# fp32r products with a four-column table for the rows and weights of the expert slots

**Trace summary.** One profiled execution on the slowest core, in us unless ns is written; L12 is line 12 of the kernel. 1 busy time (PEld: TensorE's weight loads), 2 busy tenths in 40 slices (PEclk: granted clock), 3 DMA queues, 4 the chain that ended last, 5 costly groups with the idle time before them and its releaser, 6 DMA issues.

```text
span 1518.1 us, 19375 instructions
## 1 busy us (share of the span) xinstructions
PE 1469.3 (97%) x6716; PEld 1210.5 (80%) x6716; DVE 1216.1 (80%) x995; ACT 1004.1 (66%) x825; POOL 190.7 (13%) x182
## 2 busy tenths in 40 slices
PE   6999899999999889999999999999999999999996
PEld 5887688887887678888888888888888888888885
DVE  5798554447788678888888888888888888888887
ACT  4775443334685447777777777777777777777774
POOL 2790100001592000000000000000000000000000
PEclk9999999999999989999999999999999999999999
DMA  9555465545554469999999999999999999999993
GB/s 354 194 178 167 154 205 185 191 167 180 194 194 140 172 245 371 378 362 391 388 340 396 392 362 375 391 369 366 390 373 365 392 370 362 395 382 350 386 374 139
DMA packets 192570, 458.47 MB, mean 302 GB/s; under 512 B 7472, under 2 KB 9568, under 8 KB 192528
## 3 DMA queue, kind: packets, MB, share of 16 engines
q1 hardware_dynamic: 188720, 445.15, 81.0%
q0 software_dynamic: 3808, 12.77, 2.8%
HBM read 450.02 MB, written 7.86 MB: 302 GB/s over the span
## 4 chain that ended last, share of the span: by engine, by line
PE 89%; DVE 6%; ACT 4%; issue 1%; DMA 0%; ACTq 0%; SPq 0%; DVEq 0%
PE ps L1248 28%; PE ps L1250 28%; PE ps L1249 28%; DVE w_lo L799 2%; PE ps L1426 2%; ACT w_hi L515 2%; DVE h L820 1%; PE ps L1300 1%; DVE newton L814 1%; ACT h L523 1%; DMA gain<-in_l_norm 0%; ACT actT_hi L530 0%; PE ps L1506 0%; PE ps L1516 0%; ACT b_tok L737 0%
## 5 line engine op out<-in xcount | busy, mean ns | idle before, releaser
L799 DVE TENSOR_TENSOR w_lo<-raw,w_hi 128x2048 fp32r<-128x2048 f32 x419 | 961.7, 2306 | 242.7 <-ACT w_hi L515 240.6
L515 ACT ACTIVATE w_hi<-raw 128x2048 fp32r<-128x2048 f32 x421 | 805.9, 1916 | 267.6 <-PE ps L1250 266.0
L1248 PE MATMUL ps<-w_hi,actT_hi 128*128 128x512 f32 (+1 forms) x1440 | 567.1, 394 | 10.8 <-DVE w_lo L799 8.0
L1250 PE MATMUL ps<-w_hi,actT_lo 128*128 128x512 f32 (+1 forms) x1440 | 559.3, 388 | 0.0
L1249 PE MATMUL ps<-w_lo,actT_hi 128*128 128x512 f32 (+1 forms) x1440 | 558.4, 388 | 0.0
L1248 PEld LDWEIGHTS ps<-w_hi,actT_hi 128*128 128x128 f32 x1440 | 271.3, 188 | 68.9 <-DVE w_lo L799 9.7
L1250 PEld LDWEIGHTS ps<-w_hi,actT_lo 128*128 128x128 f32 x1440 | 271.0, 188 | 56.4
L1249 PEld LDWEIGHTS ps<-w_lo,actT_hi 128*128 128x128 f32 x1440 | 271.6, 189 | 52.8
L1248 PE MATMUL ps<-w_hi,branch_hi 128*128 128x512 f32 x600 | 236.3, 394 | 2.7 <-DVE w_lo L799 1.5
L1250 PE MATMUL ps<-w_hi,branch_lo 128*128 128x512 f32 x600 | 234.1, 390 | 0.0
L1249 PE MATMUL ps<-w_lo,branch_hi 128*128 128x512 f32 x600 | 233.8, 390 | 0.0
(11 more groups left out here) (166 smaller groups left out, 489.0 us busy)
## 6 DMA issues: line engine op xcount, KB each, us to landing
raw<-in_l_moe_w SPq DMA_DIRECT2D x336, 1024.0 KB, 7.3
raw<-in_l_w_in SPq DMA_DIRECT2D x36, 1024.0 KB, 5.2
raw<-in_l_ffn_w SPq DMA_DIRECT2D x33, 1024.0 KB, 5.0
raw<-in_l_w_o SPq DMA_DIRECT2D x8, 1024.0 KB, 4.9
raw<-in_l_w_b SPq DMA_DIRECT2D x4, 1024.0 KB, 4.9
raw<-in_l_w_a SPq DMA_DIRECT2D x4, 1024.0 KB, 4.8
gain<-in_l_norm POOLq DMA_DIRECT2D x3, 512.0 KB, 4.8
sum_rows<-x POOLq DMA_DIRECT2D x3, 512.0 KB, 6.3
```

The source lines that it names most:

```text
L515: nc.scalar.activation(w_hi[u.split][:, :], raw[u.raw][:, :], ACT.Copy).then_inc(unit_hi, 1)
L799: nc.vector.tensor_tensor(w_lo[u.split][:, :], raw[u.raw][:, :], w_hi[u.split][:, :], ALU.subtract).then_inc(unit_lo, 1)
L1248: mm(dst, act_hi, wh, start=start, stop=False)
L1250: return mm(dst, act_lo, wh, start=False, stop=stop)
```

**Starting point.**

| what | value |
|---|---|
| time, median of 3 runs | 1521.48 us (1518.24 to 1521.51) |
| the profiled execution: its time, its span | 1519.95 us, 1518.1 us |
| PE (TensorE products) busy | 1469.3 us, 97% |
| DVE (VectorE) busy | 1216.1 us, 80% |
| ACT (ScalarE) busy | 1004.1 us, 66% |
| chain that ended last, by engine | PE 89%, DVE 6%, ACT 4%, issue 1% |
| slots' products, PE L1524 | 32 records, median 251 ns; first at 544.2 us, last at 1293.6 us |

**Reference program.**

```python
def swiglu(h, w1, w3, w2):
    return (jax.nn.silu(h @ w1) * (h @ w3)) @ w2          # w1, w3: 1024 x 3584, w2: 3584 x 1024

def moe_ffn(h, router, we1, we3, we2):
    logits = (h @ router).astype(jnp.float32)
    top_vals, top_idx = lax.top_k(logits, TOP_K)           # TOP_K = 2 of 8 experts
    top_w = jax.nn.softmax(top_vals, axis=-1)
    combine = jnp.sum(jax.nn.one_hot(top_idx, N_EXPERTS) * top_w[..., None], axis=-2)
    out = jnp.zeros_like(h)
    for e in range(N_EXPERTS):
        out = out + combine[..., e:e + 1] * swiglu(h, we1[e], we3[e], we2[e])
    return out
...
for layer in range(DEPTH):                                 # DEPTH = 2
    x = x + token_mixer(rmsnorm(x, norm1[layer]), ...)
    h = rmsnorm(x, norm2[layer])
    x = x + (swiglu(h, ...) if layer % 2 == 0 else moe_ffn(h, ...))
return rmsnorm(x, final_norm)
```

**Patch.** The row and weight columns move to a table of their own, `learnt`, in fp32r, with four columns per expert and token tile: row, the weight rounded to fp32r, the remainder, and the remainder again. `sel` is written as fp32r, and read as fp32 where it is gathered with or transposed. The slots' products are fp32r with four columns in place of fp32 with two. VectorE does two more instructions in `slots_of`, one more copy in each `select`, and a sum over two columns in place of a copy in `slots`.

```diff
-        route = sb("route", [E, 4 * TT])
+        route = sb("route", [E, 2 * TT])
+        learnt = sb("learnt", [E, TT, 4], F32R)
...
-        cur = sb("cur", [4 * TT])
+        cur = sb("cur", [2 * TT])
+        cur_learnt = sb("cur_learnt", [TT, 4], F32R)
...
-        sel = sb("sel", [TT, P])
+        sel = sb("sel", [TT, P], F32R)
...
-                parts = route[:, :, 2 * TT:4 * TT].rearrange("p e (t a) -> p e t a", a=2)
-                done(v.tensor_tensor(parts[:, :, :, 0], token_of[:, :].rearrange("p (a t) -> p a t", a=1).to_broadcast([P, E, TT]),
+                weight = route[:, :, TT:2 * TT]
+                done(v.tensor_tensor(learnt[:, :, :, 0], token_of[:, :].rearrange("p (a t) -> p a t", a=1).to_broadcast([P, E, TT]),
                                      route[:, :, 0:TT], ALU.subtract))
-                done(v.tensor_copy(parts[:, :, :, 1], route[:, :, TT:2 * TT]))
+                done(v.tensor_copy(learnt[:, :, :, 1], weight))
+                done(v.tensor_tensor(learnt[:, :, :, 2], weight, learnt[:, :, :, 1], ALU.subtract))
+                done(v.tensor_copy(learnt[:, :, :, 3], learnt[:, :, :, 2]))
...
                 nc.vector.tensor_copy(cur[:, :].rearrange("p (a n) -> p a n", a=1),
                                       route[:, bass.ds(e, 1), :]).then_inc(cur_ready, 1)
+                nc.vector.tensor_copy(cur_learnt[:, :, :].rearrange("p t (a n) -> p a t n", a=1),
+                                      learnt[:, bass.ds(e, 1), :, :])
                 eng.wait_ge(cur_ready, i + 1)
...
-                nc.vector.tensor_copy(slot_weight[:, bass.ds(i, 1)], ps[:, SLOT_BANK, 1:2])
+                nc.vector.tensor_reduce(slot_weight[:, bass.ds(i, 1)], ps[:, SLOT_BANK, 1:3], AX.X, ALU.add)
...
-                        last = mm(ps[:, 2 + b, P * (k % 4):P * (k % 4) + P], h[:, t, P * k:P * k + P], sel[:, t, :],
+                        last = mm(ps[:, 2 + b, P * (k % 4):P * (k % 4) + P], h[:, t, P * k:P * k + P], sel[:, t, :].bitcast(F32),
...
-                    last = mm(ps[:, SLOT_BANK, 0:2], sel[:, t, :], cur[:, 2 * TT + 2 * t:2 * TT + 2 * t + 2],
+                    last = mm(ps[:, SLOT_BANK, 0:4], sel[:, t, :], cur_learnt[:, t, :],
...
-                        last = nc.tensor.transpose(ps[:, 5, P * t:P * t + P], sel[:, t, :], ident[:, :])
+                        last = nc.tensor.transpose(ps[:, 5, P * t:P * t + P], sel[:, t, :].bitcast(F32), ident[:, :])
```

**After the run.** Run time stayed within half a per cent, down by 0.18%.

| what | before | after |
|---|---|---|
| median, 13 executions each | 1520.22 us (1518.24 to 1521.71) | 1518.27 us (1516.47 to 1518.81) |
| the profiled execution: span | 1518.1 us | 1516.7 us |
| PE busy, instructions | 1469.3 us, 6716 | 1468.1 us, 6700 |
| DVE busy, instructions | 1216.1 us, 995 | 1216.8 us, 1005 |

The ratio of the times is 0.9982, with a 95% interval of 0.9975 to 0.9990: the kernel is faster by 0.18%, about 2.7 us (1.5 to 3.8). "No measurable change" was wrong, although 1518.27 us lies inside the range.

What follows compares the result with a forecast made beforehand. TensorE was taken to bound the expert layer. Items -0.7 us, routing +0.6 and first slots -0.2 summed to about -0.3 us, deemed indistinguishable from nothing; forecast 1521.0 us, range 1518.0 to 1524.0.

Steps and rivals of the forecast that it cites:

- No measurable change: Whole kernel: predicted 1521.0 us, with chance 0.92 for within 0.3% and 0.04 each for faster or slower by over 0.3%.
- TensorE sets the time: Expert layer, 1200 to 1300 us: TensorE's products fill 99.72 of 100 us at full granted clock, VectorE 88.43.
- half of the slots' records go: Slots' products of each item: fp32r needs one record, not two, saving about 0.18 us an item, 1.5 us for eight.
- Half of that is lost: Seven later items: VectorE's later low part makes TensorE wait, losing 0.1 us an item and leaving 0.7 us gained.
- The longer routing: Chain before the first item: two more instructions and one more copy are three exposed steps, 0.6 us lost.
- the first slots give back 0.2: First item's own slots: their shorter products return 0.2 us against the added routing steps.
- a way to a slower end: Before the first gather: longer idle keeps the clock low, as much again as 4.6 us giving 1526.1 us; slower chance 0.04.
- The missing 0.19 of the clock over 536 to 560 us: Around the first gather: granted clock 0.81, so 0.19 of 24 us is missing, 4.6 us.

**Why the prediction was wrong.**

The kernel became 2.7 us (1.5 to 3.8) faster because TensorE's products for the slots became shorter, and this paid in two places: in the two profiled executions 1.3 us in the seven later items, and some 1.6 us where a stretch at half clock, just behind the first item's slots, did not occur. The kernel before has that stretch in a part of its executions, so on average it is worth less than 1.6 us. With the products alone made fp32r and no instruction added, the kernel took 0.9976 of the time before; with the change's VectorE work kept and the products turned back to fp32, 0.9997.

- *TensorE sets the time, and half of the slots' records go: 0.18 us an item.* Right. A later item's slots held the next weight product up for 0.37 us before and 0.16 us after, and an item from 119.82 to 119.63 us: 7 x 0.19 = 1.3 us. The Trainium skill, FP8 and Floating Point Precision, TensorE Precision Notes, says that true fp32 makes four passes through the array. In these traces an fp32 product shows two records and an fp32r one shows one, and the two times stand at about 2.3 to 1; the four passes are not seen one by one.
- *Half of that is lost, since VectorE's extra copy and a slower comparison delay the low part that TensorE needs next.* The wait exists, but its size and its cause were wrong. From the first copy of the select to the subtraction it was 0.59 us before and after: the new copy runs in the time in which the comparison waits for the first copy, and the comparison takes 284 ns, as before. TensorE, done with the slots sooner, does reach the wait for the low part: in six of seven later items the next product starts 0.055 to 0.056 us after the low part's end, where it was 0.25 to 0.30 us before. By the distance to the last slots' record (0.13 to 0.15 us against 0.11) this costs an estimated 0.02 to 0.04 us an item, and it is the same with the products alone in fp32r and no copy added. The items gained 1.3 us, not 0.7.
- *The longer routing costs 0.6 us before the first item, and the first slots give back 0.2.* Mis-sized, mildly. The longer chain cost 0.45 us (two instructions; the copy was free here too), the first slots gave back 0.2 us, and the gather itself 0.26 us, since more of it fell past the end of the half-clock stretch that begins in the routing. The net is -0.03 us. The 0.26 us is partly luck: in the other traces with the longer chain the gather took 5.8 to 6.2 us, against 6.04 us here and 6.30 us before.
- *The clock is no term of the sum; it is named only as a way to a slower end, if a longer idle holds it low.* This is the step that failed. In the two traces the change in the clock was the largest single part of the gain, and it had the other sign. The missing 0.19 of the clock over 536 to 560 us, which was read as one lag after the idle time, came from two stretches: a long one, which kept its 17.1 us, and a second one, 3.4 us from 545.1 us, after TensorE had finished the gather, idled 1.41 us, made the first slots and just begun the weight products. The second is absent after, and the stretch from the first weight product to the second item's slots went from 30.13 to 28.30 us, of which 0.19 us are the second slots.

The sum stood at -0.3 us, and the two traces, compared without a like stretch at 177.9 us in code that did not change, differ by -2.96 us. Of the gap some 1.6 us are the missing clock term, 0.6 us the saving counted as lost in the items, and 0.4 us the start of the first item. That 1518.27 us lies within the stated 1518.0 to 1524.0 us is no merit of the mechanism: the kernel before alone spreads over 1518.24 to 1521.71 us.

How far the clock's part is shown: the times of the kernel before lie on three levels, near 1518.4, 1520.1 and 1521.9 us, one half-clock stretch of 3.4 us apart; the third needs two such stretches. With the first item alone in fp32r and the seven others in fp32 the kernel took 0.9989 of the time before, with items still at 119.83 us. With the old fp32 products and only the first slots moved into the idle time ahead of them it took 0.9988. In neither did the profiled execution show the stretch, nor did any of their 23 times reach the third level, on which 9 of 23 executions of the kernel before lay beside them. Over all runs, none of 47 executions of the four kernels that get to the first weight products sooner (1.41 or 1.66 us after the gather's end, not 1.88) lay on a third level of its kernel, against 39 of 80 of the kernel before and 11 of 34 of the three others that take as long as it (on the third or above). So the gain hangs on how soon TensorE is back at its weight products after the first gather, and the kind of product counts only through its length. The Trainium skill, TensorE: Matmul & The Clock Gate, What's actually happening, says that a gate sets TensorE's clock by how busy the engine has lately been. The traces agree in kind: the clock fell behind idle times (1.41 us here, 1.97 us ahead of the stretch at 177.9 us), and here it stayed up in all four traces in which less stood between gather and weight products.

What stays open is what decides a single execution. With fp32 in the first item's slots alone the stretch was expected back, but the trace didn't have it, and 10 of 11 times lay below 1519.6 us; with that item's fp32r products made twice, 5 of 12 times went up by the price of a stretch, while the trace had none. The traces point to where the long half-clock stretch ends: with 1.88 us from the gather's end to the weight products, the short stretch followed when the long one had ended 1.10 and 1.22 us before the gather's end, and not when it had ended 1.49 and 1.66 us before it; with the block shorter or moved it did not follow at 1.17 and 1.22 us either. No run moved that point by itself, so this is argued from eight traces and not shown. The kernels with fp32 in the first item's slots alone and with that item's products made twice also needed 0.05 to 0.08 us more for an item than the changed one, with the same instructions there; this wasn't explained.

**What to carry to other kernels.**

Where an idle gap of TensorE is followed by dense work, look at the granted clock in narrow windows behind the gap, and price small products there not by their own length alone: 0.2 us of them decided, in a part of the executions, about 1.6 us. On an engine that is full, a saving of 0.2 us an item is nearly all kept if the other engine's added work fits into a wait that it has already; then look how far the next wait lies, as here a margin of 0.25 to 0.30 us was used up. Before counting an added instruction, look whether its neighbours start back to back or wait for one another.

**What the runs showed of the hardware.**

- The granted clock can fall for only 3.4 us and right in the first dense products, after an idle time of 1.41 us: the 512-column products then start 0.43 us apart in place of 0.23.
- A stretch of 3.4 us at half clock costs about 1.6 us in the weight products: from the first one to the second item's slots it was 30.06 and 30.13 us with it and 28.50 to 28.54 us without, where the second slots are fp32 too.
- Whether such a stretch occurs differs from one execution of the same kernel to the next, and the times come in levels: 80 executions of the kernel before, on the chips of these runs, split into 11 below 1519, 30 from 1519.6 to 1520.9 and 39 above 1521.3 us.
- fp32r products with two and with four columns cost the same within 0.02 us an item: items of 119.65 and 119.63 us.
- A small VectorE copy that waits for nothing started 0.06 us after its predecessor, where a dependent one started 0.2 us after it.
